# Score groups in three PSUM bank pairs, whole value tiles, a sine table loaded by hand, later square sums

**Trace summary.** How to read it: one execution, slowest core, us unless ns; L and a number is a source line. 1 busy time by engine, 2 the same in 40 slices (tenths; PEclk the granted TensorE clock), 3 DMA queues, 4 the chain that set the end, 5 groups by cost and what they waited for, 6 DMA issues and landing times.

```text
span 569.0 us, 9607 instructions; the slowest of 8 cores (566.5 to 569.0 us)
## 1 busy us (share of the span) xinstructions
PE 554.3 (97%) x3970; PEld 504.5 (89%) x3970; DVE 340.7 (60%) x614; ACT 208.1 (37%) x359; POOL 52.5 (9%) x65
## 2 busy tenths in 40 slices
PE   8999989999999999999999999999999999999996
PEld 7777967877898778799999999999999999999884
DVE  2678887889889667671455555000433155588893
ACT  3873423333441422243533333001001254454582
POOL 0000000000000000003100000111000300055550
PEclk9999999999999999999999999999999999999999
DMA  7968401121520104059999999999999889644570
GB/s 183 330 187 272 100 0 38 38 74 38 184 66 10 39 0 149 0 143 320 339 342 340 340 337 329 297 338 339 326 342 354 327 275 286 215 149 149 166 241 37
DMA packets 20715, 114.36 MB, mean 201 GB/s; under 512 B 2624, under 2 KB 4288, under 8 KB 11456
## 3 DMA queue, kind: packets, MB, share of 16 engines
q1 hardware_dynamic: 20672, 113.76, 62.2%
HBM read 109.03 MB, written 0.52 MB: 193 GB/s over the span
## 4 chain that ended last, share of the span: by engine, by line
PE 83%; DVE 8%; ACT 5%; DMA 2%; issue 1%; SPq 1%; DVEq 0%; ACTq 0%
PE PS L679 36%; PE PS L443 12%; PE PS L497 11%; PE PS L658 9%; PE PS L548 3%; PE PS L615 3%; PE PS L516 2%; DMA Xr<-x 2%; PE PS L716 2%; PE PS L718 2%; PE PS L717 2%; DVE Xr L1040 1%; DVE Kb L1106 1%; ACT XGh L804 1%; ACT Sc L847 1%
## 5 line engine op out<-in xcount | busy, mean ns | idle before, releaser
L679 PE MATMUL PS<-XG,ring 128*128 128x134 f32 (+2 forms) x1792 | 204.6, 276 | 1.3 <-issue 1.1
L679 PEld LDWEIGHTS PS<-XG,ring 128*128 128x128 f32 x1792 | 203.4, 190 | 1.9 <-issue 1.9
L1214 DVE SCALAR_TENSOR_TENSOR T<-raw,par,T 128x132 f32<-128x132 f32 (+1 forms) x176 | 68.8, 438 | 10.3 <-ACT T L937 7.6
L937 ACT ACTIVATE T<-raw,par 128x132 f32<-128x132 f32 (+1 forms) x88 | 41.8, 492 | 48.1 <-DVE raw L1202 48.1
L1202 DVE TENSOR_TENSOR raw<-PS,Rm 128x134 f32<-128x134 f32 (+1 forms) x88 | 24.5, 291 | 57.7 <-PE PS L679 43.1
L658 PE MATMUL PS<-H,ring 128*128 128x132 f32 (+1 forms) x480 | 54.7, 276 | 0.5 <-DVE XO L1183 0.5
L658 PEld LDWEIGHTS PS<-H,ring 128*128 128x128 f32 x480 | 54.2, 190 | 0.8 <-issue 0.8
L497 PE MATMUL PS<-Wvh,XGh 128*128 128x512 f32 x128 | 52.6, 411 | 0.1
L497 PE MATMUL PS<-Wvh,XGl 128*128 128x512 f32 x128 | 50.1, 391 | 0.0
L497 PE MATMUL PS<-Wvl,XGh 128*128 128x512 f32 x128 | 50.0, 391 | 0.0
L443 PE MATMUL PS<-XGh,Wkh 128*128 128x512 f32 x128 | 43.5, 401 | 1.7 <-ACT Wkh L807 1.5
(11 more groups left out here) (131 smaller groups left out, 731.9 us busy)
## 6 DMA issues: line engine op xcount, KB each, us to landing
ring<-up SPq DMA_DIRECT2D x44, 1024.0 KB, 23.2
ring<-cin SPq DMA_DIRECT2D x8, 1536.0 KB, 37.5
ring<-down SPq DMA_DIRECT2D x8, 1408.0 KB, 28.5
ring<-rows SPq DMA_DIRECT2D x22, 512.0 KB, 4.3
Wvr<-wv SPq DMA_DIRECT2D x4, 1024.0 KB, 12.9
rot<-rot SPq DMA_DIRECT2D x32, 128.0 KB, 2.3
Xr<-x SPq DMA_DIRECT2D x6, 512.0 KB, 12.2
Wkr<-wk SPq DMA_DIRECT2D x6, 512.0 KB, 3.4
```

The lines of the kernel that those rows point to most:

```text
L679: ins = pe.matmul(bank(b)[:, 0:W - 2 * s], ring[u % SLOTS][:, c:c + P], XG[:, kt, own(s)], start=kt == 0, stop=kt == KT - 1)
L937: act.activation(T[p % 2][kind][:, 0:n - 2], raw[p % 2][kind][:, 1:n - 1], ACT.Identity, bias=ffn_col(l, p, kind, 3), scale=ffn_col(l, p, ...
L1214: dve.scalar_tensor_tensor(out=t, in0=raw[p % 2][kind][:, off:off + n - 2], scalar=ffn_col(l, p, kind, c), in1=t, op0=ALU.mult, op1=ALU.ad ...
```

**Starting point.**

| what | value |
|---|---|
| three runs | 570.73, 620.94, 662.43 us |
| the profiled execution: time | 570.83 us |
| the profiled execution: span of its slowest core | 569.0 us |
| TensorE matmuls busy | 554.3 us (97%) |
| VectorE busy | 340.7 us (60%) |
| ScalarE busy | 208.1 us (37%) |
| granted TensorE clock, all cores | 0.997 to 1.000 |

**Computes.**

```python
h = rms_norm(x, g)
q, k, v = split(h @ w_qkv, 3)            # 8 heads, each two q/k components of 64, v of 128
q = apply_rotary(q, cos, sin) * 64 ** -0.5
k = apply_rotary(k, cos, sin)
lam = exp(sum(lq1 * lk1)) - exp(sum(lq2 * lk2)) + 0.2
p = softmax(einsum('bqhcd,bkhcd->bhcqk', q, k))
o = (p[:, :, 0] - lam * p[:, :, 1]) @ v
x = x + (rms_norm(o, subln_g) * 0.8) @ w_o
```

**Patch.** The third score group moves from banks 4 and 5 to banks 2 and 3. The value tiles get a bank each by a list, the outputs of the heads other banks, and the waits follow. One contraction tile more stands ahead of step T, one fewer between M and the key projection, and no value tile is cut across two heads any longer. The square sums move behind four contraction tiles of value tile 2. ScalarE loads the table of the sine by an instruction of its own right after the first value eviction, and the exponential of lambda moves behind the sines, its use in VectorE behind the second rotation of keys.

```diff
@@ -268,29 +268,29 @@
 
         V_FIRST = 4
         STEPS = [
-            k_step(2, [("v", 0, 4, range(0, 5))], [("v", 0, 4, range(5, 6))], [("v", 0, 4, range(6, KT))], []),
-            k_step(3, [("v", 0, 5, range(0, 5))], [("v", 0, 5, range(5, 6))], [("v", 0, 5, range(6, KT))], []),
-            k_step(4, [("v", 0, 6, range(0, 5))], [("v", 0, 6, range(5, 6))], [("v", 0, 6, range(6, KT))], []),
-            k_step(5, [("v", 0, 7, range(0, 5))], [("v", 0, 7, range(5, 6))], [("v", 0, 7, range(6, KT))],
+            k_step(2, [("v", 0, 4, range(0, 6))], [("v", 0, 4, range(6, 7))], [("v", 0, 4, range(7, KT))], []),
+            k_step(3, [("v", 0, 5, range(0, 6))], [("v", 0, 5, range(6, 7))], [("v", 0, 5, range(7, KT))], []),
+            k_step(4, [("v", 0, 6, range(0, 6))], [("v", 0, 6, range(6, 7))], [("v", 0, 6, range(7, KT))], []),
+            k_step(5, [("v", 0, 7, range(0, 6))], [("v", 0, 7, range(6, 7))], [("v", 0, 7, range(7, KT))],
                    [("av", 0)]),
             k_step(6, [("av", 1), ("av", 2)], [("av", 3)], [("v", 1, 0, range(0, 4))], [("v", 1, 0, range(4, KT))]),
-            k_step(7, [("v", 1, 1, range(0, 5))], [("v", 1, 1, range(5, 6))], [("v", 1, 1, range(6, KT))],
-                   [("v", 1, 2, range(0, 4))]),
-            [("v", 1, 2, range(4, KT)), ("v", 1, 3, range(0, 1)), "T", ("v", 1, 3, range(1, 3)), "M",
-             ("v", 1, 3, range(3, KT)), ("v", 1, 4, ALL), "D", ("v", 1, 5, ALL)],
-            [("v", 1, 6, range(0, 5)), "T", ("v", 1, 6, range(5, 7)), "M", ("v", 1, 6, range(7, KT)), ("v", 1, 7, ALL),
-             ("ss", 0), ("ss", 1), ("av", 4), "D", ("av", 5), ("av", 6), ("ss", 2), ("wo", 0, range(0, 4)),
-             ("wo", 1, range(0, 4)), ("wo", 2, range(0, 4)), ("av", 7), ("wo", 0, range(4, 6)),
+            k_step(7, [("v", 1, 1, range(0, 6))], [("v", 1, 1, range(6, 7))], [("v", 1, 1, range(7, KT))], []),
+            [("v", 1, 2, range(0, 6)), "T", ("v", 1, 2, range(6, 7)), "M", ("v", 1, 2, range(7, KT)), ("v", 1, 3, ALL),
+             ("v", 1, 4, range(0, 5)), "D", ("v", 1, 4, range(5, KT))],
+            [("v", 1, 5, range(0, 6)), "T", ("v", 1, 5, range(6, 7)), "M", ("v", 1, 5, range(7, KT)), ("v", 1, 6, ALL),
+             ("v", 1, 7, ALL), ("ss", 0), ("ss", 1), ("av", 4), "D", ("av", 5), ("av", 6), ("ss", 2),
+             ("wo", 0, range(0, 4)), ("wo", 1, range(0, 4)), ("wo", 2, range(0, 4)), ("av", 7), ("wo", 0, range(4, 6)),
              ("wo", 1, range(4, 6)), ("wo", 2, range(4, 6)), ("ss", 3), ("wo", 3, range(0, 6)),
              ("wo", 4, range(0, 6)), ("wo", 5, range(0, 6))] + [("wo", m, range(6, KT)) for m in range(6)],
         ]
 
         O_BANK = (0, 1, 6, 7, 2, 4, 0, 1)
-        AV_BANK = (2, 3, 2, 3, 1, 0, 2, 3)
+        AV_BANK = (2, 4, 5, 2, 1, 0, 2, 3)
+        V_BANK = (4, 5, 2, 3, 4, 5, 4, 5, 3, 5, 4, 0, 1, 5, 0, 1)
 
         def v_ps(b, t):
 
-            return bank((4, 5)[t] if b == 0 and t < 2 else 2 + t % 2)
+            return bank(V_BANK[b * TT + t])
 
         def av_ps(h):
             return bank(AV_BANK[h], W)
@@ -305,7 +305,7 @@
 
 
 
-        S_GROUPS = ((0, 3, 4), (3, 6, 6), (6, 8, 4))
+        S_GROUPS = ((0, 3, 4), (3, 6, 6), (6, 8, 2))
 
         def scores_ps(b, n):
             return PS[:, b * HALF:(b + 2) * HALF].rearrange("p (c n) -> p c n", c=2)[:, :, 0:n * W]
@@ -475,19 +475,24 @@
                 if kt == KT - 1:
                     ins.then_inc(k_proj, 1)
 
-            values_begun = [0]
-
             def project_v(b, t, kts):
 
                 n = b * TT + t
                 if kts[0] == 0:
-                    if n in (2, 3):
+                    if n == 2:
                         pe.wait_ge(k_copied, 1)
-                    elif n > 3:
-                        pe.wait_ge(v_evac, n - 1)
-                    for g in range(values_begun[0]):
-                        if AV_BANK[g] == 2 + t % 2 and AV_BANK[g] not in AV_BANK[g + 1:values_begun[0]]:
-                            pe.wait_ge(av_evac, g + 1)
+                    elif n == 3:
+                        pe.wait_ge(ln_done, 2)
+                    elif n == 8:
+                        pe.wait_ge(s_evac, 15)
+                    elif n in (4, 5, 6, 7, 9, 10):
+                        pe.wait_ge(s_evac, 3 * (n - 4) + 1)
+                    elif n in (11, 12):
+                        pe.wait_ge(k_copied, HEADS)
+                    elif n == 13:
+                        pe.wait_ge(s_evac, 3 * 7 + 1)
+                    elif n in (14, 15):
+                        pe.wait_ge(v_evac, n - 2)
                 c = slice(t * P, (t + 1) * P)
                 for kt in kts:
                     if t == 0 and kt % 4 == 0:
@@ -503,13 +508,21 @@
 
                 if h == 0:
                     pe.wait_ge(q_made, 3)
-                    pe.wait_ge(v_evac, 2)
+                if h == 5:
+                    pe.wait_ge(av_evac, 3)
+                else:
+                    pe.wait_ge(v_evac, h + 4 if h else 2)
                 pe.wait_ge(k_made, h + 1)
                 for i, (t0, t1, b) in enumerate(S_GROUPS):
                     if i == 1:
                         wait(pe, coef_made, h)
                     elif i == 2:
-                        pe.wait_ge(s_evac, 3 * h + 1)
+                        if h == 0:
+                            pe.wait_ge(v_evac, 4)
+                        elif h in (4, 5):
+                            pe.wait_ge(av_evac, (1, 4)[h - 4])
+                            if h == 5:
+                                pe.wait_ge(v_evac, 9)
                     for t in range(t0, t1):
                         for c in range(2):
                             rows = slice(c * HD, (c + 1) * HD)
@@ -539,19 +552,21 @@
             def values(h):
                 pe.wait_ge(a_made, h + 1)
                 pe.wait_ge(v_evac, TT * (h // VB + 1))
-                for g in range(h):
-                    if AV_BANK[g] == AV_BANK[h] and AV_BANK[h] not in AV_BANK[g + 1:h]:
-                        pe.wait_ge(av_evac, g + 1)
+                if h < 4:
+                    pe.wait_ge(s_evac, (12, 13, 13, 15)[h])
+                elif h == 6:
+                    pe.wait_ge(s_evac, 3 * HEADS)
                 if h == 4:
                     pe.wait_ge(k_copied, HEADS)
                 for t in range(TT):
                     ins = pe.matmul(av_ps(h), V[:, t, h * VD:(h + 1) * VD], A[:, h % 4, t, :],
                                     start=t == 0, stop=t == TT - 1)
                 ins.then_inc(av_done, 1)
-                values_begun[0] = h + 1
 
             def subln_sum(j):
                 pe.wait_ge(osq_made, j + 1)
+                if j < 2:
+                    pe.wait_ge(v_evac, 14)
                 wait(pe, oln_done, j - 1)
                 pe.matmul(bank(4 + j % 2, N2), ones[:, :], rot[j % 2][:, 0:N2], start=True, stop=True
                           ).then_inc(oss_done, 1)
@@ -566,6 +581,7 @@
                     first_k(h, kt)
             project_v(0, 0, ALL)
             project_v(0, 1, ALL)
+            project_v(0, 2, range(0, 4))
 
             pe.wait_ge(sq_added, KT - 1)
             for half in range(2):
@@ -577,7 +593,7 @@
                 ins = pe.matmul(bank(3)[:, 2 * t:2 * t + 2], acc_all[:, t * P:(t + 1) * P],
                                 ones[:, 0:2], start=True, stop=True)
             ins.then_inc(sums_done, 1)
-            project_v(0, 2, ALL)
+            project_v(0, 2, range(4, KT))
 
             pe.wait_ge(xgo_made, KT)
             pe.wait_ge(ln_done, 1)
@@ -591,7 +607,6 @@
                     ins = pe.matmul(q_ps(h), wq(h, kt), YQ[:, kt, :],
                                     start=kt == 0, stop=kt == KT - 1)
                 ins.then_inc(q_proj, 1)
-            pe.wait_ge(ln_done, 2)
             for t in range(3, V_FIRST):
                 project_v(0, t, ALL)
 
@@ -872,13 +887,13 @@
                 act.activation(z, z, ACT.Exp, scale=-0.5).then_inc(oz_made, 1)
 
             evacuate_v(0, 0)
-            act.wait_ge(lam_sum, 4)
-            act.activation(lam[:, 2:4], lam[:, 0:2], ACT.Exp).then_inc(lam_exp, 1)
-            act.wait_ge(par_in, 16)
+            act.preload_act_table_set("trig_and_small")
             act.wait_ge(tab, 10)
             act.activation(sin_r[:, :], sin_r[:, :], ACT.Sin).then_inc(sin_done, 1)
             act.activation(cos_r[:, :], cos_r[:, :], ACT.Sin).then_inc(sin_done, 1)
             act.preload_act_table_set("natural_log_exp_and_others")
+            act.wait_ge(lam_sum, 4)
+            act.activation(lam[:, 2:4], lam[:, 0:2], ACT.Exp).then_inc(lam_exp, 1)
             evacuate_v(0, 1)
             swap_k(1)
             split_wk(2)
@@ -1070,11 +1085,6 @@
                 dve.reduce_sum(lam[:, c:c + 1], pr, axis=AX_X).then_inc(lam_sum, 1)
             dve.tensor_scalar(lam[:, 5:6], par[:, C_SUBG:C_SUBG + 1], 1.0 - LAMBDA_INIT, None, ALU.mult
                               ).then_inc(lam_done, 1)
-            dve.wait_ge(lam_exp, 1)
```

(7 more changed lines are left out.)

**Estimate beforehand.** TensorE, busy 97% of the span, was taken to bound the kernel; about 2.7 us by the first maximum and 3.2 us in the other heads made 5.9 of 570.8 us, so 565 us, 8 in 10 between 562 and 569.

**Outcome.** Change in run time: -0.93%.

The changed kernel took 566.34 us (median of six executions, 566.0 to 566.72); the kernel before took 570.73 to 571.88 us in the four executions to compare with. The ratio is 0.9907, 95% interval 0.9896 to 0.9917: 5 us less. The profiled execution took 566.42 us, its slowest core 564.6 us against 569.0 us before.

The account below looks back on a forecast made before the run.

Parts of the forecast that it names:

- The score stop: In every head, the third score group waits for the first's eviction; removing this saves 0.45 us each, 3.2 us in seven heads.
- The row maximum: Its last fold ends at 102.41, the transposes come at an estimated 102.6, so it must not become the next wait.
- The forecast's way to 579 us: VectorE's softmax chain turns saved stops into waits for maximum or sum; new bank waits add 1 us a head; slower by over 2%: 0.03.
- The sines start 2.3 us earlier: First head's rotary chain: with the table loaded ahead, sines start about 2.3 us earlier, drawing the first maximum's wait forward.
- By the first maximum about 2.7 us: Gain up to the first head's maximum: about 2.7 us, its score stop and the square sum included.
- the first head's score stop: The third score group's wait for the first's eviction in the first head: 0.45 us, counted within the 2.7 us.
- the square sums: TensorE's 0.6 us wait at the square sum, hidden by half a value tile, counted within the 2.7 us.

**Why the prediction held, and which of its terms did not.**

The forecast was 565 us with 562 to 569 us as range and "within 2%"; 566.34 us lies in it, and the gain was 5 us where 5.9 us were forecast. The main cause of the gain is the third pair of PSUM banks for the scores: it removes a stop in every head, and behind the first head's maximum each core becomes 4.3 us faster (188.4 us to 184.15 us from the first transposes to the first up-projection; 0.7 us of that is a contraction tile moved ahead of the transposes). With the banks, value tiles and their waits alone a later head took 19.90 us at full clock, as in the changed kernel, against 20.4 to 20.5 us before.

- *The score stop costs 0.45 us a head, 3.2 us in seven heads.* Right, a little small: 0.51 us a head, 3.6 us. The idle time in front of the third group leaves out what the queue loses in restarting; from the first score load to the next value tile the stretch of the second head shrank by 0.53 us, from 2.55 to 2.02 us, which is nearly all that the head won.
- *The row maximum does not become the next wait, though it fits with little to spare.* Right: in the second head it was ready 0.4 us ahead of the transposes. VectorE did not turn the saved stops into waits either: it still had time to spare, though less (its waits for the spreading of the sum fell from 6.6 to 4.4 us). The forecast's way to 579 us did not come about.
- *The sines start 2.3 us earlier.* Right: the tables were scaled 2.07 us after the angles instead of 4.50 us, 2.4 us earlier. The table load took 1.28 us and now lies ahead of the angles; before the change the sine followed 0.02 us behind it. The Trainium skill's "ScalarE: Activation LUTs", section "What ACT_TABLE_LOAD costs", puts a load at 1283 ns and with its drain at 2.66 us; the trace agrees with the load, but no drain of that size shows in it, and the measurement decides here.
- *By the first maximum about 2.7 us are won, the first head's score stop and the square sums included.* This is the term that was mis-sized: the slowest core won 1.4 us there. 0.7 us of it is the contraction tile that now fills TensorE's wait for the maximum, and only 0.7 us is left of VectorE's 2.4 us. The forecast let the earlier sines pass on to the maximum and put the rotation's other input at nothing: the halves of the first keys, swapped by DMA. They land 12.3 to 13.9 us after their issue, behind 3.5 MB of weights. Before the change they were in time, as VectorE took them 8.2 us after the angles; ready for them 5.8 us after, it waited 1.45 us. Another 0.15 us went to the product of lambda, which now stands inside that chain. Three of the four cores that did not wait won 2.2 us ahead of the transposes; in the fourth, at 1.8 us, TensorE came last. The forecast's own terms, 2.3, 0.45 and 0.6 us, do not add up to 2.7 us either, and it does not say how they overlap.
- *The first head's score stop (0.45 us) and the square sums (0.6 us) are part of that sum.* They were not in the deciding core. Before the change the first transposes came 27.88 to 27.89 us after the angles in all eight cores, and with the banks, value tiles and waits alone 27.87 us in the one core that ran at full clock: VectorE sets that point, so what TensorE saves ahead of it turns into the wait for the first maximum. That wait was 1.4 us before and is 1.5 us after.

That the time lies so near the forecast is in part luck. In the span of the slowest core the first head gave 1.3 us less than forecast and the later heads 0.4 us more; 0.3 us were won behind the attention part, and 0.86 us were lost ahead of the angles, and neither was forecast.

Shown by the traces: what the banks and value tiles bring in the later heads, VectorE as what sets the first head in the slowest core, the transfer as the new wait there and its place on the path to the end. The wait does not explain alone which cores end last: of the 4.4 us by which the slowest core comes out of the attention part behind one of the fastest, 2.8 us were there before the first head, when the angles were ready. Not shown: that an earlier issue of the transfer brings the rest. With the transfer issued between the two loads of query weights no core waited for it, and it landed at most 4.1 us after the angles, early enough for VectorE at full clock; but no run of that kernel reached full clock.

**What to carry to other kernels.**

When a chain is to start earlier, look at everything its later steps take in, and ask when each of these lands now, not whether it is waited for now: the old lateness may be hiding a second one just behind. A small transfer that the next step needs should not stand behind megabytes without a look at which is needed first: here 128 KB landed 12.3 to 13.9 us after their issue behind 3.5 MB, where such transfers take 2.3 us in the median. And measure from an event inside the chain (here the end of the angles) in all cores: a distance that is equal in all cores to a hundredth points at one engine's chain, the rows of waits say which, and another engine's saving ahead of that point is worth nothing as long as that chain sets it.

**What the runs showed of the hardware that was not expected.**

In each pair of neighbouring cores (0 and 1, 2 and 3, ...) one core took 1.6 to 4.5 us longer than the other in all six executions of the changed kernel, and which one it was changed from execution to execution. In its trace the four longer ones were those that waited for the swap, and their DMA engines were busy 98 to 100% from 45 to 60 us (279 to 294 GB/s), the others' 73 to 81% (226 to 249 GB/s): their loads ran on later. The trace before has the same pattern, 97 to 100% against 71 to 75% and spans 1.3 to 2.3 us apart. The Trainium skill's "HBM Reference", section "Specifications (TRN2)", says that the two cores of a pair share its bandwidth; this pattern agrees, though no run here took one core of a pair away.
